# Small attention products: spliced between the tiles of dense products, or in strings between them

## The edit

The chunk ends are issued in three groups with a dense tile (q1, r0) between each two; before, the first two groups followed one another. Levels 5 and 6 and the sample outputs, which ran one head at a time inside dense tiles, stand in whole strings between dense tiles. The keys of the two prompt chunks are turned together ahead of the diagonal, into two halves of a bank, and read out in one copy to a buffer twice as wide. The update and outputs of chunk 0 follow gate 0, those of chunk 1 and of the samples follow gate 1, and gates 2 and 3 run after one another. ScalarE's copies follow the new order. The arithmetic is the same.

```diff
@@ tensor
             ends(0)
+            streamed(("q", 1), h_hi, h_lo, KT)
             ends(1)
-            streamed(("q", 1), h_hi, h_lo, KT)
+            streamed(("r", 0), h_hi, h_lo, KT)
             ends(2)
-            for m in range(2):
-                streamed(("r", m), h_hi, h_lo, KT)
+            streamed(("r", 1), h_hi, h_lo, KT)
...
-            for m in range(3, KT):
-                streamed(("gs", m), h_hi, h_lo, KT, inner=(lambda h: level_head(m // 2 + 3, h)) if m in (4, 6) else None)
-                if m == 7:
-                    diagonal()
-
-            def keys_back(c):
-
-                a, w = CHUNKS[c]
-                if c == 0:
+            def keys_back(chunks):
+
+                if chunks == (0, 1):
                     pe.wait_ge(k_read, 4)
                     pe.wait_ge(mul_ready, len(LEVELS) + 1)
                 else:
-                    pe.wait_ge(s_ready, c)
+                    pe.wait_ge(s_ready, 2)
+                for x, c in enumerate(chunks):
+                    a, w = CHUNKS[c]
+                    for t in range(2):
+                        last = pe.transpose(ps[0:w, 3, 256 * x + P * t:256 * x + P * (t + 1)], k_e[:, t, a:a + w], ident[:, :])
+                last.then_inc(ket_done, 1)
+
+            for m in range(3, KT):
+                streamed(("gs", m), h_hi, h_lo, KT)
+                if m == 3:
+                    level(5)
+                if m == 6:
+                    level(6)
+            keys_back((0, 1))
+            diagonal()
...
             gate(0)
-            keys_back(0)
-            gate(1)
             update(0)
             outs(0)
+            gate(1)
+            update(1)
+            outs(1)
+            outs(2)
             gate(2)
-            keys_back(1)
-            outs(1)
-            gate(3, lambda h: outs_head(2, h))
-            update(1)
+            gate(3)
             for h in range(HEADS):
                 dense_free(("on", h))
...
@@ scalar
             ends_out(0)
-            ends_out(1)
             high(last_chunk(("q", 0)) + 3)
             out_copy(("q", 1), q_t[:, 1, :], scale=DK ** -0.5)
-            ends_out(2)
+            ends_out(1)
             high(last_chunk(("q", 1)) + 3)
...
             for m in range(2):
                 high(last_chunk(("r", m)) + 2)
                 out_copy(("r", m), r_sb[:, m, :])
+                if m == 0:
+                    ends_out(2)
...
+            keys_out((0, 1))
             gate_out(0)
-            keys_out(0)
             high(CHUNK_OF["gg", 3][0])
+            o_out(0)
             gate_out(1)
             high(CHUNK_OF["gg", 4][0])
-            o_out(0)
-            gate_out(2)
-            keys_out(1)
             o_out(1)
+            o_out(2)
             act.wait_ge(scan_done, 1)
             copy(xs_odd[64:128], xs[64:128, 1]).then_inc(xs_odd_ready, 1)
+            gate_out(2)
             high(CHUNK_OF["gg", 5][0])
-            o_out(2)
             gate_out(3)
```

More of the change, by code:

```diff
@@ L227, in build @@
         de, k_e, q_e = (view(f["j"], 520 * (x + 4), 2, N) for x in range(3))
-        ke_t = f["j"][:, 3640:3896]
+        ke_t = view(f["j"], 3640, 2, 256)
         u_stage = view(f["c"], 0, KS, J, COWN + 2)
@@ L891, in keys_back @@
                 else:
-                    pe.wait_ge(s_ready, c)
-                for t in range(2):
-                    last = pe.transpose(ps[0:w, 3, P * t:P * (t + 1)], k_e[:, t, a:a + w], ident[:, :])
-                last.then_inc(ket_done, 1)
+                    pe.wait_ge(s_ready, 2)
[3 more added lines that the diff above has]
+                        last = pe.transpose(ps[0:w, 3, 256 * x + P * t:256 * x + P * (t + 1)], k_e[:, t, a:a + w], ident[:, :])
@@ L897, in update @@
+                last.then_inc(ket_done, 1)
+            for m in range(3, KT):
[6 more added lines that the diff above has]
+            diagonal()
             def update(c):
                 a, w = CHUNKS[c]
-                pe.wait_ge(ket_read, c + 1)
+                pe.wait_ge(ket_read, 1 + c // 2)
+                if c == 1:
+                    pe.wait_ge(s_ready, 1)
@@ L901, in update, with outs @@
                 for t in range(2):
-                    last = pe.matmul(ps[:, 3, 256 * t:256 * (t + 1)], ke_t[0:w, P * t:P * (t + 1)],
+                    last = pe.matmul(ps[:, 3, 256 * t:256 * (t + 1)], ke_t[0:w, c % 2, P * t:P * (t + 1)],
                                      v_sb[0:w, c, 256 * t:256 * (t + 1)], start=True, stop=True)
                 last.then_inc(upd_done, 1)
-            def outs_head(c, h):
+            def outs(c):
                 a, w = CHUNKS[c]
[L909 to L924, removed]
@@ L926, in outs @@
-            def outs(c):
-                for h in range(HEADS):
-                    outs_head(c, h)
-            def gate(m, inner=None):
-                streamed(("gg", m), h_hi, h_lo, KT, inner=inner)
+                pe.wait_ge(mul_ready, len(LEVELS) + 2)
+                if c == 0:
+                    pe.wait_ge(diag_read, 1)
+                if c == 1:
+                    pe.wait_ge(s_ready, 1)
+                if c == 2:
+                    pe.wait_ge(st_landed, 16)
+                    pe.wait_ge(o_read, 1)
@@ new lines, in outs @@
+                for h in range(HEADS):
+                    rows, t = rows_of(h)
+                    out = ps[:, 4 + 2 * (c % 2) + h % 2, w * t:w * (t + 1)]
+                    pe.matmul(out, v_sb[0:w, c, DV * h:DV * (h + 1)], att[:, h % 2, 2 * c + t, :] if c < 2 else att_d[0:w, h % 2, t, :],
+                              start=True, stop=False)
+                    last = pe.matmul(out, st[rows, (0, 1, 3)[c], t, :], q_e[rows, t, a:a + w], start=False, stop=True)
+                last.then_inc(o_done, 1)
@@ L934, in chunk_outputs, with gate @@
+            def gate(m):
+                streamed(("gg", m), h_hi, h_lo, KT)
             def chunk_outputs(x):
@@ L971, in _ @@
             chunk_outputs(0)
-            keys_back(2)
+            keys_back((2,))
             chunk_outputs(1)
@@ L1285, in _, with keys_out @@
                 high(last_chunk(("gs", m)) + 3)
[L1287 to L1292, removed]
+            def keys_out(chunks):
+                w = CHUNKS[chunks[0]][1]
+                act.wait_ge(ket_done, 1 + chunks[0] // 2)
+                copy(ke_t[0:w, 0:len(chunks), :], ps[0:w, 3, 0:256 * len(chunks)].rearrange("p (c n) -> p c n", c=len(chunks))
+                     ).then_inc(ket_read, 1)
             def o_out(c):
@@ L1346, in _ @@
             rows_out(0)
-            keys_out(2)
+            keys_out((2,))
             high(CHUNK_OF["gg", 6][0])
```

## The program it belongs to

```python
h = rmsnorm(x, g_mix)
z = h @ w_in                      # u | q | k | v | r | a_low | gate_s5 | gate_gla
y5, s5_re, s5_im = s5_mixer(u, ...)          # x_t = A x_{t-1} + B u_t, y = Re(C x) + D u
z5 = gelu(y5); o5 = z5 * sigmoid(z5 @ w_s5_glu)
glog = log_sigmoid(a_low @ w_gate_up + b_gate) / 16
# GLA: S_t = diag(exp(glog_t)) S_{t-1} + k_t^T v_t ; o_t = q_t S_t, by chunks:
o = att @ v + (q * exp(b)) @ S               # att: decayed q.k inside the chunk
S = exp(b_last) * S + (k * exp(b_last - b))^T @ v
og = rmsnorm_per_head(o) * g_gla_norm * silu(r)
x = x + (sigmoid(gate_s5) * (o5 @ w_s5_br) + sigmoid(gate_gla) * (og @ w_gla_br)) @ w_out
x = x + relu(rmsnorm(x) * g_ffn @ w_ff1) ** 2 @ w_ff2
y = rmsnorm(x) * g_final
```

## The kernel as it stood

| | us |
|---|---|
| median of 3 timed runs | 652.6 (649.77 to 655.02) |
| profiled execution | 655.56 |
| span of its slowest core (core 1) | 653.8 |
| spans of cores 0 to 7 | 648.0, 653.8, 650.2, 650.1, 648.3, 647.9, 649.6, 642.9 |
| TensorE busy, core 1 | 628.1 (96%) |
| VectorE busy | 442.3 (68%) |
| ScalarE busy | 333.8 (51%) |
| share of the chain of waits on TensorE | 72% |

### Its profile

One profiled execution on the slowest core, in us unless ns is written; L12 is line 12 of the kernel. 1 busy time (PEld: TensorE's weight loads), 2 busy tenths in 40 slices (PEclk: granted clock), 3 DMA queues, 4 the chain that ended last, 5 costly groups with the idle time before them and its releaser, 6 DMA issues.

```text
span 653.8 us, 11891 instructions; the slowest of 8 cores (642.9 to 653.8 us)
## 1 busy us (share of the span) xinstructions
PE 628.1 (96%) x4660; PEld 588.7 (90%) x4660; DVE 442.3 (68%) x912; ACT 333.8 (51%) x609; POOL 23.8 (4%) x27
## 2 busy tenths in 40 slices
PE   4899989999999999999999999899999999999994
PEld 4598969889897999999988899899999999999994
DVE  5368898788988756588795116887887767545442
ACT  5585556555435335545333448656666666434320
POOL 0000000000000000011000000000400000001010
PEclk9889979999999998999999599999999999999998
DMA  7731431623110348534394313656666555655611
GB/s 198 263 88 43 129 110 56 202 88 144 65 67 2 122 44 195 143 100 128 61 194 110 103 59 96 203 158 188 189 198 187 189 180 188 216 172 168 218 53 66
DMA packets 35434, 88.01 MB, mean 135 GB/s; under 512 B 11681, under 2 KB 15410, under 8 KB 33970
## 3 DMA queue, kind: packets, MB, share of 16 engines
q1 hardware_dynamic: 35378, 87.25, 45.5%
HBM read 81.78 MB, written 4.28 MB: 132 GB/s over the span
## 4 chain that ended last, share of the span: by engine, by line
PE 72%; DVE 9%; DMA 6%; issue 4%; ACT 4%; SPq 2%; DVEq 2%; POOL 1%; POOLq 0%; ACTq 0%
PE ps L547 20%; PE ps L549 19%; PE ps L548 19%; DMA f_raw<-wpack 3%; PE ps L596 2%; DMA f_c<-xpR 2%; DVE f_ue L1432 2%; DVE r_w L1432 1%; PE ps L760 1%; DVE r_ub L1671 1%; PE ps L941 1%; PE ps L943 1%; PE ps L587 1%; PE ps L675 1%; SPq L414 1%
## 5 line engine op out<-in xcount | busy, mean ns | idle before, releaser
L548 PE MATMUL ps<-r_ub,r_w 128*128 128x260 f32 (+1 forms) x584 | 166.3, 285 | 0.0
L1013 ACT ACTIVATE r_w<-f_raw 128x1024 fp32r<-128x1024 f32 x108 | 113.9, 1057 | 91.0 <-DMA f_raw<-wpack 73.6
L1432 DVE TENSOR_TENSOR r_w<-f_raw,r_w 128x1024 fp32r<-128x1024 f32 x108 | 134.2, 1245 | 38.2 <-ACT r_w L1013 35.4
L548 PEld LDWEIGHTS ps<-r_ub,r_w 128*128 128x128 f32 (+1 forms) x584 | 110.9, 190 | 0.2
L547 PE MATMUL ps<-r_ub,r_w 128*128 128x260 f32 (+1 forms) x328 | 98.1, 299 | 0.4 <-DVE f_g L1432 0.4
L549 PE MATMUL ps<-r_ub,r_w 128*128 128x260 f32 (+1 forms) x328 | 94.2, 287 | 0.0
L547 PE MATMUL ps<-r_c,r_w 128*128 128x260 f32 x320 | 91.3, 285 | 2.2 <-ACT f_ue L1376 1.0
L547 PE MATMUL ps<-r_w,r_ub 128*128 128x272 f32 (+1 forms) x224 | 81.7, 365 | 9.7 <-DVE r_w L1432 9.6
L548 PE MATMUL ps<-r_c,r_w 128*128 128x260 f32 x320 | 90.3, 282 | 0.0
L549 PE MATMUL ps<-r_c,r_w 128*128 128x260 f32 x320 | 90.2, 282 | 0.0
L549 PE MATMUL ps<-r_w,r_ub 128*128 128x272 f32 (+1 forms) x224 | 78.7, 351 | 0.0
(11 more groups left out here) (262 smaller groups left out, 1113.3 us busy)
## 6 DMA issues: line engine op xcount, KB each, us to landing
f_raw<-wpack SPq DMA_DIRECT2D x108, 512.0 KB, 4.5
f_c<-xpR SPq DMA_DIRECT2D x14, 512.0 KB, 5.5
f_ub<-xpT SPq DMA_DIRECT2D x6, 1024.0 KB, 4.9
pc_scratch<-f_h SPq DMA_DIRECT2D x4, 576.0 KB, 3.4
f_w<-pc_scratch SPq DMA_DIRECT2D x4, 576.0 KB, 10.3
f_ue<-wuka_d SPq DMA_DIRECT2D x8, 256.0 KB, 6.8
f_ue<-wuka_d SPq DMA_DIRECT2D x4, 272.0 KB, 6.9
f_raw<-xoT SPq DMA_DIRECT2D x1, 1040.0 KB, 8.1
```

What stands on the lines that cost most here:

```text
L548: pe.matmul(out, ah, bl, start=False, stop=False, skip_group_check=shared)
L1013: return act.activation(out, src, ACT.Copy, **kw)
L1432: return dve.tensor_tensor(out, a, b, op)
```

## Expected

TensorE was taken to bound the changed stretch, except at the diagonal, which waits for VectorE. Core 1 gains 2 + 3.5 + 1.5 = 7 us, but core 2 (650.2 us) only 3.5, so 647 us was forecast, range 641.5 to 651.5.

## Timing with the edit

Change in run time: -0.81%.

Over 20 timed executions of each, the changed kernel took 650.47 us (median, 647.32 to 706.15) against 654.14 us (649.77 to 708.78); the ratio is 0.9919, with a 95% interval of 0.9902 to 0.9936. That is 0.8% faster, 5.3 us of 654.14. The spans of the other six cores of the changed kernel are 638.8 to 647.2 us.

A forecast was written before the change was run, and what follows sets the result against it.

The forecast's parts named there:

- The forecast of 647 us: Whole kernel: 647 us after the change, range 641.5 to 651.5.
- within 1%: Whole kernel: time changes by no more than 1% either way, chance 0.53; faster by over 1% had 0.42.
- Chunk ends: At the two chunk-end groups: a dense tile between them returns 2 us of about 2.5 us lost to the clock.
- Outputs: Core 1, 358 to 370 us: slow clock loses about 6 us; the dense pair behind wins back 3.5 us.
- The sample string: At the sample outputs: running the heads in a string instead of spliced into dense tiles saves about 1.5 us.
- Levels: Two levels in strings save about 3.8 us of TensorE, counted as nothing because the diagonal already waits for VectorE.
- The slowest core: A core that never lost its second clock (core 2, 650.2 us) gains only 3.5 us, becoming slowest at about 647.
- The feared slowdown: Over the gates: the new wait ahead of the diagonal and longer strings lower the clock too, giving 656 us.

## Looking back

### Why the prediction was right in size and wrong in some of its reasons

The main cause of the gain is TensorE's clock, given back in two places: at the chunk ends, and at the chunk outputs. The change was measured at 0.9919 (0.9902 to 0.9936), 5.3 us of 654.14. With the chunk ends split by dense tiles alone the kernel took 0.9954 of the time before; with the new order of keys, updates, outputs and gates alone, sample heads still spliced, 0.9972; with both and no string at all 0.992, the whole gain. The strings of levels and samples earned nothing that the times show.

- **The forecast of 647 us and "within 1%" held, in part by luck.** It expected 5.6 us less than 652.6; measured were 5.3 us. The 647 us is the span of core 2 (650.2 us) less 3.5, set beside times of executions, and such a time lay 1.8 us above the span of its slowest core (655.56 against 653.8 us). The terms missed to both sides: the ends gave more than assumed, about 3 us, and the sample string nothing.
- **Chunk ends: right mechanism, 2 us expected and about 3 measured.** The prediction put the loss at 2.5 us of clock and gave 2 us of it back. The loss was 3.4 us on core 1, which it looked at, and 5.1 us on four others. The stretch from the z products to the first level went from 41.7 or 43.3 us to 38.5 or 40.1: by 1.6 us on core 1 and two others, by 3.2 to 4.8 us on the other three that can be compared. With this part alone the kernel was about 3 us faster. The fall does not vanish: the one string of 56 products (8.07 us on core 1, in part at half clock) cost each core 3.4 or 5.1 us of clock, two groups of 3.3 and 3.2 us with a dense tile between them still cost 1.7 on most.
- **Outputs: the size was near, the reason failed.** The prediction blamed the long half clock on sample heads that alternate with two dense tiles (they stand in one, gate 3, after every second weight tile), and expected the clean pair of gates behind the outputs to win back 3.5 us on core 1, and the sample string 1.5 more. The stretch from the diagonal to the sums of squares did shrink there from 28.1 to 24.0 us. But with the heads spliced into gate 3 again the clock did not fall on any of eight cores, and the stretch was 23.5 us, shorter still. The new order with spliced heads, alone, did the same. What ends the long fall is the new order, in which a whole dense tile stands between the outputs of chunk 1 and the sample heads; before, one weight tile (0.55 us) did.
- **The sample string: counted as 1.5 us saved, worth nothing.** Spliced heads and a string differ by about 1.2 us at full clock: the stretch takes 23.5 us with the splices, and 24.0 - 1.7 = 22.3 us with the string if its fall is taken out. The string brings that fall on every core, 1.7 us or more, and takes the saving back. That a longer string may pull the clock down was in the prediction as a doubt; it should have been the term.
- **Levels: the verdict was right, its size was not, its reason in part.** The prediction took 1.7 us for a level with its sample parts, from a string of an earlier level without them (1.16 us); it takes 2.82, so the sample parts between its products cost 1.66 us and not 0.5. Two levels save about 1.6 us of TensorE's time (0.2 us a head, eight heads), not 3.8. Nothing of it was counted, since the diagonal waits for VectorE, and levels in strings alone measured 1.0006. But there only two cores of eight waited at the diagonal (0.95 and 0.56 us); on the other six a fall of the clock that lost 1.7 us took the saving. In the changed kernel one core whose clock held waited at the keys (0.78 us) and at the diagonal (0.57 us), and on four of the six cores used the level strings brought a fall that lost 1.7 us.
- **The slowest core: not as forecast.** A core without the fall at the outputs was to gain 3.5 us and become the slowest. After the change two such cores, 2 and 7, had spans of 640.3 and 641.8 us, and cores 0, 1 and 3, which had the fall before, 646.3 to 647.2. From the z products to the sums of squares core 2 gained 2.2 us (115.4 to 113.2), by the ends and not by a string: its outputs took 23.7 us before and 24.0 after. Which core is last in one execution says little: ahead of 236 us, where nothing was changed, the cores lost between 0 and 6.8 us of clock.
- **The feared slowdown.** Longer strings lowering the clock over the gates does happen, on all cores, but for 1.7 or 3.4 us, less than the long fall it replaces on the slow cores. The string ahead of gates 2 and 3 holds the update and outputs of one chunk and the samples, 6.65 us on core 1, where the prediction had two chunks and 5.6 us.

Which part of the order lets the clock hold, the place of that tile or that of the keys and updates which move with it, was not separated. That the order does it shows on 24 of 24 cores without a fall, in one profiled execution each of the three kernels that have it with spliced heads; with the old order 10 of 24 cores had the long fall, in one each of the three kernels that keep it.

### What to carry to other kernels

A TensorE that is busy without a gap can still run at half its clock: read the granted clock of each stretch on every core before costing any instruction, since small products that follow one another for several us may slow the dense tiles behind them, as the 8.07 us of chunk ends did here. First try a whole dense tile between two groups of small products; gathering them into longer strings saved 0.8 us a level and 1.2 us for the samples at full clock and paid for it with falls that lost 1.7 us or more. When the cores differ, as here by a fall that five of eight had, price the change for cores with the fall and without it, and take the slowest that results.

### What the runs showed of the hardware

The granted clock fell while the profile shows no idle time of TensorE: on core 1 before the change it was 0.52 and 0.50 in two windows in which TensorE was busy throughout (360 to 366 and 366 to 372 us):

```profile
360.00:366.00 6.00, 6.00 (x24) 5.45 (x25) 0.00 (x0) 2.17 (x3) 0.00 (x0) 0.52 0.00 0
366.00:372.00 6.00, 6.00 (x21) 5.09 (x20) 1.07 (x4) 1.04 (x4) 0.00 (x0) 0.50 0.32 108
```

It fell in or behind strings of small products: on core 1 before the change the chunk ends run from 253.32 us on, and the clock is 0.73 in 256 to 260 us; after it the sample string ends there at 358.02 us, and the clock is 0.72 in 358 to 364 us. Actual waits of up to 0.78 us beside the diagonal of core 0 after the change brought no fall (its clock is 1.00 in 336 to 342 us, with 4.65 of 6 us busy). The Trainium skill, "TensorE: Matmul & The Clock Gate", section "What's actually happening", describes two levels, of which the lower, 1.2 GHz, is the default and activity releases the upper, 2.4 GHz. The rows shown here agree on the levels: 0.50 inside a fall, 1.00 outside, and values between them in windows that hold both. The same page of the Trainium skill, section "HAM oscillation — how this bites in real kernels", has the rule that gaps in TensorE's work bring the fall; here it came with no gap in the profile, and the measurement decides.

Equal programs on equal data sizes fell differently from core to core: at the outputs before the change on five cores of eight, and the total lost there was 5.1 or 6.8 us or nothing. A small product's cost also depended on its neighbours: the same head of a level took 0.7 us in a string and 0.9 us inside a dense tile.
